# Attention masked through zeroed value chunks instead of a per-chunk exp bias, in a diffusion trunk layer on eight cores

### What does this kernel compute?

```python
def diff_attention(q, k, v, lam):        # two maps i = 0, 1 per head
    def block(qblk):
        s = jnp.einsum('bqhid,bkhid->bhiqk', qblk, k).astype(jnp.float32) * scale
        p = jax.nn.softmax(s, axis=-1)
        pd = (p[:, :, 0] - lam * p[:, :, 1]).astype(v.dtype)
        return jnp.einsum('bhqk,bkhe->bqhe', pd, v)
...
    if ctx_k is None:                    # prompts: 32 x 256 tokens, each prompt sees itself alone
        k_all, v_all = k, v
    else:                                # 2 samples x 1024 tokens: 512 cached keys and their own 1024
        ...
        k_all = jnp.concatenate([ctx_k.reshape(N, L, N_HEADS, 2, HEAD_DIM), k_lat], axis=1)
        v_all = jnp.concatenate([ctx_v, v], axis=1)
    o = diff_attention(q, k_all, v_all, lam)
    o = rmsnorm(o, subln_g) * (1.0 - lambda_init)
```

### What was edited?

Every exponential of the large group covers all 512 queries with one bias (column 36, the softmax shift without a mask). The mask moves into the values: a second copy Vo of the eight own value chunks, with its column of ones, is multiplied with sflag = 1 - cflag (0 on a core of prompts, 1 on a core of a sample), and the four cached chunks are multiplied in place. A tile of queries takes Vo where its prompt is not the chunk's, Vaug otherwise. Vo lies in the memory of uT. The twelve ScalarE copies and the one VectorE operation that they read from stand between the convolution and the first iteration.

```diff
+        Vo = R1[:, 0:2080].bitcast(BF16).rearrange("p (t h e) -> p t h e", t=8, h=4)
...
+        sflag = small[:, 105:106]
...
                         if ci < 8:
-                            chunk = (128 * ci, ci, [ci * 4 + 2 * qb, ci * 4 + 2 * qb + 1])
+                            chunk = (128 * ci, ci, [36])
                         else:
-                            chunk = (1280 + 128 * (ci - 8), 10 + ci - 8, [32 + ci - 8])
+                            chunk = (1280 + 128 * (ci - 8), 10 + ci - 8, [36])
...
             for t in range(nt):
                 bb = t // 2
-                S.op("pe", lambda e, t=t, bb=bb: e.matmul(
-                    bank(ob0 + bb, 129, 129 * (t % 2)), lhsT=PT[:, pt_, 128 * t:128 * t + 128], rhs=Vaug[:, vt, h, 0:129],
+                if nt == 4 and vt < 8 and (q0 + 128 * t) // 256 != vt // 2:
+                    vsrc, VB = Vo[:, vt, h, 0:129], VOB[vt]
+                else:
+                    vsrc, VB = Vaug[:, vt, h, 0:129], VA[vt]
+                S.op("pe", lambda e, t=t, bb=bb, vsrc=vsrc: e.matmul(
+                    bank(ob0 + bb, 129, 129 * (t % 2)), lhsT=PT[:, pt_, 128 * t:128 * t + 128], rhs=vsrc,
                     start=(ci == 0 and t % 2 == 0), stop=(ci == nch - 1), skip_group_check=True),
-                    reads=[PTB[pt_], VA[vt]], writes=[PB[ob0 + bb]])
+                    reads=[PTB[pt_], VB], writes=[PB[ob0 + bb]])
...
         cg_ = conv_gen()
         for _ in cg_:
             pass
+        S.alias(VOB, UT)
+        S.op("dve", lambda e: e.tensor_scalar(out=sflag, in0=cflag, scalar1=-1.0, scalar2=1.0, op0=ALU.mult, op1=ALU.add),
+             reads=[CST], writes=[SFL])
+        for t in range(8):
+            S.op("act", lambda e, t=t: e.activation(out=Vo[:, t, :, :].rearrange("p h e -> p (h e)"),
+                                                     in_=Vaug[:, t, :, :].rearrange("p h e -> p (h e)"),
+                                                     func=AF.Copy, scale=sflag),
+                 reads=[VA[t], SFL], writes=[VOB[t]])
+        for t in range(10, 14):
+            S.op("act", lambda e, t=t: e.activation(out=Vaug[:, t, :, :].rearrange("p h e -> p (h e)"),
+                                                     in_=Vaug[:, t, :, :].rearrange("p h e -> p (h e)"),
+                                                     func=AF.Copy, scale=sflag),
+                 reads=[VA[t], SFL], writes=[VA[t]])
         emit_S(0)
         emit_S(1)
...
+        S.alias(UT, VOB)
         S.alias(YCM, R2_MIX)
```

More of the change, by code:

```diff
@@ L360, in build_program @@
         SS4 = Buf("ss4")
+        VOB = [Buf("Vo%d" % i) for i in range(8)]
+        SFL = Buf("sflag")
         PP0, PP1, PP2 = Buf("pp0"), Buf("pp1"), Buf("pp2")
```

### What does the profiler show before the change?

How to read it: one execution, slowest core, us unless ns; L and a number is a source line. 1 busy time by engine, 2 the same in 40 slices (tenths; PEclk the granted TensorE clock), 3 DMA queues, 4 the chain that set the end, 5 groups by cost and what they waited for, 6 DMA issues and landing times.

```text
span 1197.9 us, 16018 instructions; the slowest of 8 cores (1177.2 to 1197.9 us)
## 1 busy us (share of the span) xinstructions
PE 930.7 (78%) x5732; PEld 488.8 (41%) x5732; DVE 354.1 (30%) x532; ACT 440.7 (37%) x846; POOL 49.2 (4%) x78
## 2 busy tenths in 40 slices
PE   0239996999999147776988887493489999999990
PEld 0115553555555113332544444252145555555550
DVE  0051221221000736742533544606422222210007
ACT  0161110111222264523589998263631111112230
POOL 1000000000000010040000000000000000000000
PEclk9999997999999558988999999596689999999995
DMA  9922436355422990333420000027712332352004
GB/s 185 219 39 36 71 58 98 57 84 82 64 36 36 167 150 0 92 86 78 79 54 1 1 2 1 1 36 115 132 21 51 71 71 45 75 97 49 1 1 176
DMA packets 16110, 81.38 MB, mean 68 GB/s; under 512 B 3744, under 2 KB 4384, under 8 KB 9248
## 3 DMA queue, kind: packets, MB, share of 16 engines
q0 software_dynamic: 10992, 62.95, 32.2%
q1 hardware_dynamic: 5040, 17.39, 4.3%
HBM read 132.80 MB, written 10.49 MB: 120 GB/s over the span
## 4 chain that ended last, share of the span: by engine, by line
PE 69%; DMA 13%; ACT 7%; DVE 7%; issue 4%; DVEq 0%; SPq 0%; ACTq 0%; POOLq 0%
PE ps L522 19%; PE ps L561 16%; PE ps L557 16%; PE ps L844 5%; DMA ring<-wmod 5%; DMA xTs<-xT 5%; PE ps L713 4%; PE ps L827 3%; ACT R L506 3%; PE ps L626 2%; DMA vout<-tmp_t 2%; DVE xTs L540 1%; DVE tmp_t L538 1%; PE ps L513 1%; PE ps L492 1%
## 5 line engine op out<-in xcount | busy, mean ns | idle before, releaser
L557 PE MATMUL ps<-R,ring 128*128 128x512 bf16 (+1 forms) x1056 | 220.9, 350 | 38.5 <-ACT R L506 28.2
L522 PE MATMUL ps<-R,ring 128*128 128x512 bf16 (+1 forms) x1248 | 229.9, 345 | 0.0
L561 PE MATMUL ps<-R,ring 128*128 128x512 bf16 (+1 forms) x1056 | 216.5, 349 | 0.0
L565 ACT ACTIVATE tmp_t<-ps 128x512 f32<-128x512 f32 x132 | 69.5, 526 | 323.2 <-PE ps L557 235.1
L567 DVE TENSOR_TENSOR R<-ps,tmp_t 128x512 bf16<-128x512 f32 x132 | 79.6, 603 | 318.1 <-PE ps L561 317.4
L522 PEld LDWEIGHTS ps<-R,ring 128*128 128x128 bf16 x1248 | 122.5, 98 | 106.0 <-issue 1.9
L557 PEld LDWEIGHTS ps<-R,ring 128*128 128x128 bf16 x1056 | 104.2, 99 | 134.2 <-issue 50.8
L561 PEld LDWEIGHTS ps<-R,ring 128*128 128x128 bf16 x1056 | 104.4, 99 | 90.2 <-issue 6.0
L838 ACT ACTIVATE PT<-ps,small 128x256 bf16<-128x256 f32 (+1 forms) x336 | 138.2, 599 | 0.6 <-PE ps L827 0.5
L844 PE MATMUL ps<-R,PT 128*128 128x129 bf16 x800 | 81.4, 223 | 36.7 <-ACT PT L838 24.5
L538 DVE TENSOR_TENSOR tmp_t<-R,rstd_t 128x1280 f32<-128x1280 f32 x24 | 35.7, 1486 | 251.0 <-ACT rstd_t L482 251.0
(11 more groups left out here) (96 smaller groups left out, 563.7 us busy)
## 6 DMA issues: line engine op xcount, KB each, us to landing
ring<-up POOLq DMA_DIRECT2D x22, 1024.0 KB, 10.0
ring<-wmod POOLq DMA_DIRECT2D x18, 1024.0 KB, 15.0
ring<-dn POOLq DMA_DIRECT2D x8, 1408.0 KB, 11.8
xTs<-xT SPq DMA_DIRECT2D x8, 640.0 KB, 35.9
yT<-xTs SPq DMA_DIRECT2D x8, 640.0 KB, 2.9
ring<-wc POOLq DMA_DIRECT2D x4, 768.0 KB, 9.4
kT<-R SPq DMA_DIRECT2D x4, 640.0 KB, 3.0
vout<-tmp_t SPq DMA_DIRECT2D x10, 256.0 KB, 3.9
```

The lines of the kernel that those rows point to most:

```text
L522: S.op("pe", lambda e, w=w, col=col, i=i, a=a, b=b, k=k: e.matmul(bank(i, b - a), lhsT=w[:, k, col:col + 128], rhs=rhs[k][:, a:b], start=( ...
L557: S.op("pe", lambda e, w=w, mm=mm, i=i, a=a, b=b, k=k: e.matmul(bank(i, b - a), lhsT=w[:, k, 128 * mm:128 * mm + 128], rhs=uT[:, k, a:b], ...
L561: S.op("pe", lambda e, w=w, mm=mm, i=i, a=a, b=b, k=k: e.matmul(bank(3 + i, b - a), lhsT=w[:, k, 256 + 128 * mm:256 + 128 * mm + 128], rhs ...
L565: S.op("act", lambda e, m=m, i=i, a=a, b=b: e.activation(out=tmp[:, m % 2, a:b], in_=bank(i, b - a), func=AF.Silu), excl=[PB[i]], writes=[ ...
```

### What were the times without the change?

| | |
|---|---|
| time before | 1198.54 us, median of 2 runs (1197.46 to 1199.63) |
| profiled execution | 1199.43 us; span of its slowest core 1197.9 us |
| PE busy in the span | 930.7 us (78%) |
| ACT busy | 440.7 us (37%) |
| DVE busy | 354.1 us (30%) |
| two-part exponentials (128x256), us 540 to 760 | x267, 101.0 us busy |
| one-part exponentials (128x512), us 540 to 760 | x64, 39.5 us busy |
| the cores' spans | 1177.2 to 1197.9 us |

### What was predicted before the run?

ScalarE was taken to set the pace of attention, with TensorE keeping up. The terms -19.2 + 10.6 + 8.4 + 1.0 summed to +0.8 us, about 1199.5 us; range 1191 to 1208 us.

### What happened to the run time?

The kernel now needs 0.76% more time.

The changed kernel takes 1207.34 us, the kernel before 1198.13 us in the same series: a ratio of 1.0076 (95% interval 1.0064 to 1.0089), so about 9 us slower. In the profiled execution the slowest core spans 1205.6 us, against 1197.9 us before. ScalarE is busy for 431.2 us instead of 440.7 us: the work did become less.

A forecast was written before the change was run, and what follows sets the result against it.

The forecast's parts named there:

- TensorE's clock: After the entry's idle time in attention, some four iterations at 0.86 us instead of 0.58 us cost about 1 us.
- The gross gain: In attention, 128 two-part iterations become one-part ones, each 0.15 us shorter: 19.2 us less ScalarE work.
- The entry: Between convolution and first exponential, waiting for the flag and twelve copies (7.0 us) lose 10.6 us, with TensorE idle.
- The logarithm's wait: In the postprocess between pairs, shorter exponentials only lengthen the logarithm's 0.23 us wait: 7 x 1.2 = 8.4 us given back.
- the strongest way to a slower kernel: Longer waits in each pair drop TensorE's clock; half of 192 iterations at 0.86 us: 27 us more, about 1226 us; slower 0.04.

### Why was the prediction right in its verdict and its mechanism, and where it was short?

The forecast was 1199.5 us, no change to speak of, with a range up to 1208 us; measured were 1207.34 us against 1198.13 us, a ratio of 1.0076. The range held by 0.7 us only, and the central figure was 8 us too low. The main cause is this: the change saves ScalarE about 19 us of exponentials in attention, but puts a 10.85 us stop in front of attention, and passes most of what is left to a wait for VectorE, behind which TensorE's clock falls. With the copies, and with them the mask, left out the kernel took 0.99% less than the changed one (11.8 us), with the logarithm of the postprocess three iterations later 1.38% less (16.5 us), and with TensorE kept busy during the wait 0.53% less (6.3 us).

The whole difference sits in attention. From the convolution's last ScalarE copies to the last logarithm, the slowest profiled core took 605.70 to 772.05 us before and 604.51 to 780.11 us after, 9.25 us more. The last column splits the forecast's sum by the same parts:

| part, us | before | after | difference | forecast |
|---|---|---|---|---|
| last convolution copies to the first exponential | 1.63 | 12.48 | +10.85 | +10.6 |
| first exponential to the first logarithm | 23.05 | 21.98 | -1.07 | -1.4 |
| seven distances to the eighth logarithm | 120.10 | 119.81 | -0.29 | -8.4 |
| eighth logarithm to the last | 21.57 | 21.33 | -0.24 | 0 |

So the forecast missed in one part: the seven pairs of maps between the first and the eighth logarithm, which were to get 8.4 us shorter and did not.

**The gross gain (right).** The forecast took 0.15 us for each of 128 iterations, from scores 0.73 us apart where two 256-column exponentials are used and 0.58 us where one of 512 is. With the second stage later, no logarithm waits, and a pair of maps took 16.82 us with two-part exponentials and 14.69 us with one-part ones (means of 48 distances on eight cores): 2.13 us for its 16 changed iterations, 0.13 us each, and 0.15 us each without a new stop of about 0.3 us in each pair (the remainder, below). The saving is the fixed part of an instruction: half of 0.73 us is 0.365 us for 256 columns, so 256 columns more cost 0.215 us, 0.84 ns each, and 0.15 us is what comes with every exponential. The page "ScalarE: Activation LUTs" of the Trainium skill, under "What ACT_TABLE_LOAD costs", gives 0.833 ns per element and a fixed part for every activation. The trace agrees with the slope.

**The entry (right).** The forecast was 10.6 us, from VectorE's place of the flag and twelve copies at 0.58 us. Measured were 3.30 us of waiting for the flag and 7.4 us of copies, 10.85 us in all. A wait that comes from an engine's order can be read ahead of the run: the flag needs nothing but a constant, yet it stood behind the convolution's last product.

**The logarithm's wait (right).** The forecast had the wait grow by 1.2 us in each pair, since it already waited 0.23 us for a chain on VectorE that the change leaves alone. It waited 1.44 us. Moving it three iterations on took the wait away, and the kernel became faster than the original, a ratio of 0.9938 to it. The same move in the original kernel gave a ratio of 0.9977 only.

**TensorE's clock (the term that was mis-sized).** The forecast allowed about 1 us, at the entry, and nothing in the pairs; it named a clock that falls in pair after pair as the strongest way to a slower kernel, at 27 us for half of all iterations. That way came in part. At the entry, scores were 0.86 us apart for six iterations, 1.7 us by 0.28 us each; the kernel before had four iterations at 0.83 to 0.88 us there against its usual 0.73 us, 0.5 us that the forecast left out, so the difference is 1.2 us and the allowance was near. In the pairs TensorE idles for 2.0 to 2.4 us at the logarithm's wait; behind 27 of 48 such waits on the eight cores the distance to the next logarithm rose from 16.2 us to 17.2 us and more, and the granted clock behind these 27 was 0.50 to 0.59, for the most part its 1.2 GHz level, against 1.00, the 2.4 GHz level, behind the other 21. With eight matmuls put into the wait, ScalarE waiting as long, the granted clock of that stretch rose from 0.93 to 1.00, and the seven distances took 114.01 us (636.86 to 750.87) instead of 119.81 us: the clock had cost 5.8 us, far from 27 us, because it fell behind somewhat more than half of the waits and then for a few iterations only. The page "TensorE: Matmul & The Clock Gate" of the Trainium skill, Part 1, says that the gate follows how busy the engine has been recently. The trace agrees in that no distance was long once the wait was filled (0 of 48).

**The remainder.** The forecast let the seven distances shrink by 8.4 us, to 111.7 us. At full clock they took 114.0 us, so 2.3 us, 0.3 us in each pair, are a second and smaller shortfall. The traces show where it lies. Before, ScalarE ran the 40 exponentials between two logarithms without a stop:

```profile
665.17 16.40 ACT L838 ACTIVATE PT<-ps,small 128x512 bf16<-128x512 f32 x40
```

After, also at full clock, it stops behind the sixth of them:

```profile
674.29 3.56 ACT L842 ACTIVATE PT<-ps,small 128x512 bf16<-128x512 f32 x6
...
677.07 0.61 PE L799 MATMUL ps<-idents,ppt 128*128 128x128 f32 x4
...
678.04 10.52 ACT L842 ACTIVATE PT<-ps,small 128x512 bf16<-128x512 f32 x18 [0.18 <-PE ps L831]
```

The next scores stand behind the postprocess's four transposes on TensorE (677.07); in the kernel before the same transposes (667.94) hold nothing up. At 0.58 us apart the seventh exponential would have started near 677.75, so about 0.3 us is lost, once in each pair: about 2 of the 2.3 us. No run moved the transposes alone, so that this stop goes with them is read from the traces and not tested.

### What carries over to other kernels?

Shortening the work of the engine that sets the pace pays only up to the next fixed chain: look for a wait that is already there, however short (0.23 us here), since every microsecond taken from the work in front of it returns as a wait until the waiting operation is moved. With the move, the same change ended 0.6% below the original instead of 0.8% above it; 0.2% of that is the move's own gain in the original. Setup for a cheaper inner loop counts at full price when it stands between two stages that used to follow each other directly, so its inputs are better made ahead of the stage that delays them (no run here tried that). Count a stop of the pace-setting engine twice, once for itself and once for the slower TensorE that may follow it.

### What did the runs show of the hardware that was not expected?

Idle times of 2.0 to 2.4 us on TensorE, 16 to 18 us apart, were enough to bring its granted clock to its lower level, but not every time: behind equal waits of 2.01 us in one core's trace it fell at 657.74 us and not at 675.11 us, and 21 of 48 waits on eight cores passed without it. In the kernel before, with waits of 0.8 to 1.2 us in the same place (0.80 us at 665.99 us), all 48 distances were 17.1 to 17.3 us and the slowest core's granted clock from 640 to 735 us was 1.00. Adding 1.89 us of useless matmuls to each of seven waits made the kernel 6.3 us faster.
